# Extra identity transposes on TensorE between the routing steps of a hybrid decoder layer

**Trace summary.** How to read it: one execution, slowest core, us unless ns; L and a number is a source line. 1 busy time by engine, 2 the same in 40 slices (tenths; PEclk the granted TensorE clock), 3 DMA queues, 4 the chain that set the end, 5 groups by cost and what they waited for, 6 DMA issues and landing times.

```text
span 1549.2 us, 21088 instructions
## 1 busy us (share of the span) xinstructions
PE 1398.8 (90%) x8181; PEld 1187.9 (77%) x8182; DVE 748.9 (48%) x842; ACT 637.7 (41%) x955; POOL 195.5 (13%) x281
## 2 busy tenths in 40 slices
PE   5999999899998888999998898965999999999980
PEld 4789998688944448999887578945888888888870
DVE  6544407512155543237213322567564445885557
ACT  6223314311266662027223411333554454784553
POOL 2000021000044430000000000220111111221110
PEclk7999999999999999999999899976999999999995
DMA  4111100111000022214110011275696656997678
GB/s 144 55 55 55 43 13 1 55 55 55 1 1 0 1 107 85 82 59 159 55 55 3 0 41 42 83 298 193 246 360 217 230 217 217 372 398 265 242 280 325
DMA packets 95528, 200.03 MB, mean 129 GB/s; under 512 B 4252, under 2 KB 39192, under 8 KB 95464
## 3 DMA queue, kind: packets, MB, share of 16 engines
q1 hardware_dynamic: 87640, 171.49, 31.1%
q0 software_dynamic: 7824, 27.64, 4.8%
HBM read 173.43 MB, written 25.69 MB: 129 GB/s over the span
## 4 chain that ended last, share of the span: by engine, by line
PE 82%; DVE 7%; issue 4%; ACT 4%; POOL 1%; DMA 1%; SPq 0%; POOLq 0%; DVEq 0%; ACTq 0%
PE psum L1516 14%; PE psum L1518 14%; PE psum L1517 14%; PE psum L1840 8%; PE psum L1831 6%; PE psum L1832 6%; PE psum L1833 6%; PE psum L1767 2%; PE psum L1698 2%; PE psum L1814 1%; PE psum L1699 1%; PE psum L1503 1%; ACT work L863 1%; PE psum L1858 1%; PE psum L1708 1%
## 5 line engine op out<-in xcount | busy, mean ns | idle before, releaser
L1516 PE MATMUL psum<-w_split,act_split 128*128 128x256 f32 x896 | 256.4, 286 | 10.9 <-DVE act_split L1251 5.0
L1517 PE MATMUL psum<-w_split,act_split 128*128 128x256 f32 x896 | 255.4, 285 | 0.0
L1518 PE MATMUL psum<-w_split,act_split 128*128 128x256 f32 x896 | 255.4, 285 | 0.0
L1831 PE MATMUL psum<-act_split,xT_split 128*128 128x256 f32 (+1 forms) x576 | 184.4, 320 | 2.6 <-DVE xT_split L1429 2.6
L1832 PE MATMUL psum<-act_split,xT_split 128*128 128x256 f32 (+1 forms) x576 | 184.3, 320 | 0.0
L1833 PE MATMUL psum<-act_split,xT_split 128*128 128x256 f32 (+1 forms) x576 | 184.1, 320 | 0.0
L1516 PEld LDWEIGHTS psum<-w_split,act_split 128*128 128x128 f32 x896 | 174.0, 194 | 12.8 <-DVE act_split L1251 5.9
L1517 PEld LDWEIGHTS psum<-w_split,act_split 128*128 128x128 f32 x896 | 174.0, 194 | 0.1
L1518 PEld LDWEIGHTS psum<-w_split,act_split 128*128 128x128 f32 x896 | 173.9, 194 | 0.0
L1516 PE MATMUL psum<-act_split,w_split 128*128 128x512 f32 x384 | 151.9, 396 | 9.3 <-DVE w_split L992 9.3
L1517 PE MATMUL psum<-act_split,w_split 128*128 128x512 f32 x384 | 151.2, 394 | 0.0
(11 more groups left out here) (305 smaller groups left out, 2347.9 us busy)
## 6 DMA issues: line engine op xcount, KB each, us to landing
expert_raw_b<-in_w_e SPq DMA_DIRECT2D x64, 1024.0 KB, 8.1
expert_raw_a<-in_w_e SPq DMA_DIRECT2D x32, 1024.0 KB, 6.0
arena<-in_w_in SPq DMA_DIRECT2D x14, 1024.0 KB, 5.3
arena<-in_x SPq DMA_DIRECT2D x16, 512.0 KB, 6.8
arena<-expert_rows SPq DMA_DIRECT2D x16, 512.0 KB, 9.8
arena<-in_w_out SPq DMA_DIRECT2D x4, 1024.0 KB, 4.9
arena<-in_w_mk SPq DMA_DIRECT2D x4, 1024.0 KB, 5.0
arena<-in_w_mv SPq DMA_DIRECT2D x4, 1024.0 KB, 5.0
```

Source lines behind the costliest of these rows:

```text
L1516: te.matmul(o, lhs(0, k), rhs(0, k), start=(k == 0), stop=False)
L1517: te.matmul(o, lhs(0, k), rhs(1, k), start=False, stop=False)
L1518: last = te.matmul(o, lhs(1, k), rhs(0, k), start=False, stop=(k == n - 1))
L1831: te.matmul(o, xTs[0][:, k, :], w[0][:, k, cols], start=(k == 0), stop=False)
```

**Starting point.**

| | before |
|---|---|
| median of the runs | 1549.96 us |
| the profiled execution, its own time | 1550.91 us |
| its span in the profile | 1549.2 us |
| TensorE busy | 1398.8 us (90%) |
| VectorE busy | 748.9 us (48%) |
| ScalarE busy | 637.7 us (41%) |
| share of TensorE in the chain that ended last | 82% |
| router products of the second half of the tokens | 1030.0 to 1038.2 us |
| first expert product starts | 1068.0 us |
| granted TensorE clock, 1030 to 1034 us | 0.50 |
| the same, 1036 to 1042 us | 1.00 |
| the same, 1043 to 1072 us | 0.50 |
| the same, 1074 to 1490 us | 1.00 |
| TensorE busy, 1090 to 1490 us | 400 of 400 us |

**Computes.**

```python
def hier_moe(h, w_rg, b_rg, w_re, b_re, w_e1, w_e3, w_e2):
    t = h.reshape(-1, D)
    p_g = jax.nn.softmax(t @ w_rg + b_rg, axis=-1)                 # 4 groups
    onehot_g = jax.nn.one_hot(jnp.argmax(p_g, axis=-1), N_GROUPS)
    p_sel = jnp.sum(p_g * onehot_g, axis=-1)
    e_sel = jnp.einsum('nge,ng->ne', (t @ w_re + b_re).reshape(n_tok, 4, 4), onehot_g)
    top_w, top_i = lax.top_k(jax.nn.softmax(e_sel, axis=-1), 2)    # 2 of 4 experts
    top_w = top_w / jnp.sum(top_w, axis=-1, keepdims=True)
    gate = ...                                                     # p_sel * top_w at the two experts
    for g in range(N_GROUPS):
        a = jnp.einsum('nd,edf->nef', t, w_e1[g])
        u = jnp.einsum('nd,edf->nef', t, w_e3[g])
        y = y + jnp.einsum('nef,efd->nd', jax.nn.silu(a) * u * gate[:, g, :, None], w_e2[g])
```

**Patch.** TensorE gets a helper `keep_busy(n, bank)` that transposes the 128x128 identity `n` times into the first 128 columns of a PSUM bank that nobody reads at that point. It is called four times: 48 times ahead of the wait for the marks, 56 times ahead of the wait for the one-hot marks, 36 times behind the table's product (ahead of the wait for the gathered tokens), all into bank 5, and 20 times into bank 7 behind the first transposes of tokens (ahead of the wait for the split tokens). Nothing else differs, and no result depends on what these transposes write.

```diff
             last.then_inc(rt_pe, 1)
+            def keep_busy(n, bank=5):
+                for _ in range(n):
+                    te.transpose(psum[:, bank, 0:P], ident[:], ident[:])
+
+            keep_busy(48)
             pe.wait_ge(rt_dve, 3)
             Mf = re["M"].rearrange("p t g e -> p (t g e)")
             te.matmul(psum[:, 1, 0:NT * E], ustrict[:], Mf, start=True, stop=True)
             te.matmul(psum[:, 1, NT * E:2 * NT * E], ones[:], Mf, start=True, stop=True).then_inc(rt_pe, 1)
+            keep_busy(56)
             pe.wait_ge(hot_made, 2)
             for c in range(2):
                 pe.wait_ge(hot_made, c + 2)
@@ -1805,6 +1811,7 @@
                     last = te.matmul(psum[:, 3, 0:NB], place_hot[:, c, i, :], block_dest[:, c, i, :],
                                      start=(c == 0 and i == 0), stop=(c == 1 and i == NT - 1))
             last.then_inc(table_summed, 1)
+            keep_busy(36)
             pe.wait_ge(routed, 1)
@@ -1820,6 +1827,7 @@
             pe.wait_ge(xb_in, 16)
             for q in range(2):
                 x_transposes(q)
+            keep_busy(20, 7)
             blk = pe.alloc_register("pe_block")
```

**Estimate beforehand.** It took a serial chain through VectorE, short half-clock TensorE pieces and one gather to bound the stretch before the first expert product; 0.1 - 0.5 - 1.6 - 0.9 - 2.2 = -5.1 us gave 1545.0 us, range 1542.8 to 1549.0.

**Outcome.** Change in run time: -0.32%.

The changed kernel takes 1544.92 us (median of 8 runs, 1543.59 to 1545.97) against 1549.99 us before (8 runs, 1548.52 to 1551.06): 0.9968 of the time, 95% interval 0.9959 to 0.9977. That is 5.1 us less; the forecast was 1545.0 us.

What follows compares the result with a forecast made beforehand.

Steps and rivals of the forecast that it cites:

- The 0.59 of the forecast: TensorE's granted clock, as a share of full, within a microsecond after the first idle time, on its way to 1.2 GHz.
- first expert product: At the start of the expert loop: some 11 matmuls at 0.23 us instead of 0.43, giving back 2.2 us.
- overrun of the first group (48 transposes): In TensorE's first idle time, 5.32 us: the 48 transposes take 5.4 us and fail to fit by 0.1.
- mark matmuls: Behind the first wait: the two pairs, 0.80 us for the first pair, give back about 0.5 us.
- table's 16 matmuls: Table product: 3.56 us at half clock would become 1.8, but waiting on VectorE limits the gain to 1.6 us.
- 8 token transposes: Behind the wait for the gathered tokens: they go from 1.97 to 1.06 us, giving back 0.9 us.
- the gain reaches the end: Behind the first expert product: TensorE is busy without a gap, so the 5.1 us should reach the kernel's end.
- the table's second half waits for VectorE: In the table product: the second half of the 16 matmuls waits for VectorE's second block of marks; 1.6 us counted.
- the 36 transposes take 4.0 us: Third group, in the 5.82 us wait for the gathered tokens: at the full clock it takes 4.0 us and fits.
- a fall from the idle time ahead of the tokens: Two idle microseconds before the gathered tokens drop the clock; last group overruns, 1 to 2 us gain left, about 1548.5.
- The forecast's way to a slower kernel: Added groups run at half clock, overrun the waits by 4.8, 3.7, 1.8 and 1.6 us: about 1562 us; slower 0.07.

**Why the prediction was right, and where a step of it missed.**

The main cause of the 5.1 us: TensorE's clock. Before, it fell from the 2.4 GHz level to the 1.2 GHz level near 1042.2 us, inside the first wait and 2.7 us after the last logit transpose, with TensorE idle. (The 0.59 of the forecast is the mean of the microsecond in which it fell.) Four pieces of TensorE's work on the path then ran at half speed: the matmuls that count the marks, the 16 that sum up the table of slots, the 8 transposes of the gathered tokens, and the first part of the first expert product. With 128x128 transposes in the waits all four run at full speed. With all four groups the stage from the last logit transposes to the end of the first expert product took 31.66 us instead of 36.82. Left with only the groups ahead of the marks and the table it took 34.10 us and the kernel 0.9981 of the time before; with only the two behind the table 34.18 us and 0.9979. With 16x16 transposes instead, which filled 5.19 and 6.19 us of the first two waits while the clock was at 0.50 from 1042 us on, it took 37.05 us and the kernel 1.0003. So it is not that TensorE has instructions to run but the clock.

Where each of the 5.16 us was made, in the two traces:

| step | forecast | measured |
|---|---|---|
| overrun of the first group (48 transposes) | +0.1 | 0.0: the matmuls behind it start 0.06 us after the marks are written, in both kernels |
| mark matmuls | -0.5 | -0.5 (the mark matmuls' lead over the kernel before grows from 0.21 to 0.72 us where VectorE reads their counts) |
| table's 16 matmuls | -1.6 | -1.45 (start of the product to the read of its result: 3.60 to 2.15) |
| gather of the tokens | 0 (not in the forecast's sum) | -0.1 (4.48 to 4.38) |
| 8 token transposes | -0.9 | -0.9 (start to the split that follows: 2.07 to 1.19) |
| first expert product | -2.2 | -2.3 (7.83 to 5.57) |
| sum | -5.1 | -5.2 |

That the expert product's term came out so near is in part luck. How long the product runs slow differs from trace to trace: in the four in which it began at half clock, of kernels with nothing or with 16x16 transposes just ahead of it, the clock rose 3.4 to 5.1 us after its start, and it took 7.15, 7.69, 7.83 and 7.98 us. The forecast and the comparison both use the one trace of the kernel before.

**That the gain reaches the end** was argued from a TensorE without idle time behind the product. It held: the product ended 5.4 us sooner (5.16 from the stage, 0.23 from its earlier start), and the span fell by 5.0 us; 0.4 us of it were lost behind the product in these two executions.

**That the table's second half waits for VectorE** held and was sized nearly right: the 16 matmuls took 2.11 us, where the clock alone would give 1.8, and gave back 1.45 us and not 1.6.

**That the 36 transposes take 4.0 us** missed. This was the step of the forecast that failed: it took the full clock for the whole group. The clock fell at 1055.6 us, some 2.2 us after the table's product began, and they took 5.82 us. The forecast had feared a fall from the idle time ahead of the tokens; it came elsewhere. It did no harm because the group had 1.8 us to spare in its wait of about 5.8 us, and the fall used up all of them: the last transpose ended as the tokens landed, at 1061.18 us. The forecast had not set them aside for that, so this was luck. With 72 transposes in the second wait and 52 in the third the fall was the same, the 52 took 7.56 us, and the stage was 1.5 us longer (the kernel took 0.9973 of the time before, which the timed runs can't tell from 0.9968). The forecast's way to a slower kernel was that added transposes run at half clock and overrun their waits; this is it in a small dose.

**What the last group is worth** the forecast didn't say. Without the 20 transposes ahead of it the product began at 0.23 us a matmul, fell to 0.43 us after 1.0 us and stayed there for 3.4 us; the stage was 1.6 us longer and the kernel took 0.9978 instead of 0.9968 of the time before, two ratios whose intervals overlap.

The Trainium skill, page "TensorE: Matmul & The Clock Gate", section "What's actually happening", says that "the default state is throttled, and activity releases the throttle". The traces agree as far as 128x128 transposes go: under them the clock stayed at 1.00, or rose, at 1059 us, while they ran. They don't agree for every kind of work: under dense 16x16 transposes, with TensorE busy in the whole of each microsecond of the first group, the clock fell to 0.50 at 1042 us and didn't rise in the 6.19 us of the second group.

Open: why the clock falls 2.2 us after the start of the table's product. It did so with 1.99 us of idle time ahead of the product and with 0.23, and with nothing behind it and with transposes behind it. It would fit if this product didn't hold the clock, as the 16x16 transposes didn't. It fits too that with the last two groups alone the clock rose 5.3 us after the first of the 36 transposes, though the table's 3.57 us had gone before them without a gap. This is argued, not shown: no run changed the product. Open too is why, with the 16x16 transposes over the full length of the waits, the expert product began 0.5 us later after its tokens were split.

**What to carry to other kernels.**

Where TensorE waits several times for a few microseconds inside a serial chain and each wait is followed by a short piece on the path that the rest waits for, look at the granted clock of these pieces. Here it was half, and transposes of a resident 128x128 tile into an unused bank, cut to each wait, gave back 5.1 us in 1550. Use full tiles: 16x16 ones kept the engine busy, the clock fell all the same, and nothing was gained. Make a group shorter than its wait, so that it still fits if the clock falls inside it: in a wait of 5.8 us 36 transposes cost nothing though 3.4 us of them ran at half speed, and 52 made the stage 1.5 us longer in the trace.

**What the runs showed of the hardware.**

- An engine that the profile shows as busy may still lose its clock: 196 transposes of 16x16 filled 5.19 us, and the clock fell from 1.00 to 0.50 inside them.
- The clock can fall after work has come back. Without the 20 transposes ahead of the expert product it fell 1.0 us into that product, after a wait of 2.59 us; in the changed kernel it fell just after the table's product, and closing the gap ahead of that product from 1.99 to 0.23 us didn't prevent it.
- It stayed down for 3.4 us of dense work in the changed kernel (1055.6 to 1059.0 us) and without those 20 (1066.9 to 1070.3 us), and for about 5.3 us from the start of the router product of the kernel before (1030.0 to 1035.3 us). From the start of a first expert product that began at 0.50 it took 3.4 to 5.1 us in four kernels.
- A 16x16 transpose came every 0.027 us at either clock (196 in 5.19 us, of which the first 2.9 us at 1.00, and 226 in 6.19 us at 0.50); a 128x128 one every 0.11 us at the full clock (48 in 5.46 us) and every 0.21 us at half (worked out from 36 in 6.71 us, of which the clock was down for the first 5.3 us).
